# Delta projections of a trunk layer in seven half products for eight, with the preparation stage joined to them

## What was changed

- `prepare` and `delta_in` become one stage, `front`, with no barrier between them. The norm's scratch moves into the region that the delta tiles use later; the tokens are taken in another order, and the modulation is done in three pieces, which the beta projection follows piece by piece.
- k and q (first pair), then v and z (second pair), are projected together. For the latent tokens a pair is a 2x2 by 2x2 block product: two weight tiles and two halves of the channels against two halves of the channels and two halves of the tokens. It takes seven products of four matmuls where it took eight. The sums of tokens are made once, on VectorE, three of them (x1, x2, x3) held over `oT` and over the quarter x12 of `hT`; the sums of weights are made on GpSimd, four 128x512 operations for a pair, eight for a head. VectorE adds six 128x512 PSUM tiles for a head (`combine`). The context chunk of k and v stays as it was.
- The convolution writes straight to `cT` in five pieces for a head; the silu is in place. All four heads are written out without loops.
- In `delta`, GpSimd puts back the quarter of `hT` that x3 replaced.
- In `qkv` the `rot` matmul goes: VectorE transposes the normed tile in 32x32 blocks, multiplies its halves crosswise by a table that is laid out to match, and transposes back. PSUM banks of the projections go from three to five.
- In `branches` the early taps of a channel group are split, six and six.

```diff
-        t2 = k.sb(st, "sined", [P, 512])
+        qT32, sined = k.sb(st, "qn_turned", [P, 512]), k.sb(st, "sined", [P, 512])
+        t2 = k.sb(st, "sined_back", [P, 512])
+
+        def halves(t, i):
+
+            return t.rearrange("p (b u n) -> p b u n", u=2, n=16)[:, :, i, :]
...
-        p_q = [k.ps(st, f"p_q{i}", [P, 512]) for i in range(3)]
+        NB = 5
+        p_q = [k.ps(st, f"p_q{i}", [P, 512]) for i in range(NB)]
         p_s = [k.ps(st, f"p_s{i}", [P, 512]) for i in range(2)]
-        p_r = [k.ps(st, f"p_r{i}", [P, 512]) for i in range(2)]
 
...
-                def turn(m):
-                    r = turn_of(m)
-                    if r is not None:
-                        after(pe, "normed", m)
-                        after(pe, "sined", r - 2)
-                        nc.tensor.matmul(p_r[r % 2][:, :], k.c("rot"), qn[r % 2][:, :], start=True, stop=True) \
-                            .then_inc(s("turned"), 1)
...
                 def rotate(m):
                     r = turn_of(m)
                     if r is not None:
                         which, at, size, pos = PARTS[m % NP]
-                        after(dve, "turned", r)
+                        after(dve, "normed", m)
+                        ch.run(nc.vector.transpose(qT32[:, :], qn[r % 2][:, :]))
+                        nc.vector.tensor_tensor(halves(sined[:, :], 0), halves(qT32[:, :], 1),
+                                                halves(rope[:, 1, pos:pos + 512], 0), ALU.mult)
+                        ch.run(nc.vector.tensor_tensor(halves(sined[:, :], 1), halves(qT32[:, :], 0),
+                                                       halves(rope[:, 1, pos:pos + 512], 1), ALU.mult))
                         after(dve, "roped", r - 1)
-                        nc.vector.tensor_tensor(t2[:, :], p_r[r % 2][:, :], rope[:, 1, pos:pos + 512], ALU.mult) \
-                            .then_inc(s("sined"), 1)
-                        after(dve, "sined", r)
+                        ch.run(nc.vector.transpose(t2[:, :], sined[:, :]))
                         after(dve, "cosed", r)
                         full, off = (k.kT, CTX) if which else (k.qT, 0)
                         nc.vector.tensor_tensor(full[:, m // NP, off + pos:off + pos + 512], t1[r % 2][:, :], t2[:, :],
...
+    HK, H = KD // 2, SEQ // 2
+    RAW_CTX, RAW_LOW, RAW_HIGH = [slice(to, to + size) for _, size, to in CHUNKS]
+    SPLIT = LAT + H - 2
+    Q, K, V = 0, 1, 2
+    ROW_FROM = {K: 0, Q: LAT}
+    FOLD = [(3, 428), (2, 512)]
+    BETA = [CHUNKS[1], CHUNKS[0], CHUNKS[2]]
+    PAIRS = [(0, 1, 2, 3), (4, 3, 1, 2)]
+    per = {"load_w0": 1, "load_w1": 1, "load_w2": 1, "load_w3": 1, "part": 16, "copied": 9, "combined": 6,
+           "key_sums": 4, "value_sums": 4, "z_sigmoid": 2, "z_done": 2, "convolved": 5, "sigmoid": 4, "silu": 4,
+           "squared": 2, "summed": 2, "rooted": 2, "inverted": 2, "spread": 2, "scaled": 2}
     with ExitStack() as st:
...
+                for i, (at, size, _) in enumerate(BETA):
                     for c in range(KD // 4):
                         for j in range(4):
+                            if 4 * c + j < BY_ACT:
+                                modulated_by_act(pe, i, 4 * c + j)
+                            else:
+                                modulated_by_dve(pe, i, 4 * c + j)
                             last = nc.tensor.matmul(p_w[i][32 * j:32 * j + 32, 0:size], w16[:, 4 * c + j, :],
                                                     k.hT[:, 4 * c + j, at:at + size], start=(c == 0),
                                                     stop=(c == KD // 4 - 1))
                     last.then_inc(s("beta_rows"), 1)
                 for t in range(TOK // P):
...
+                    def product(b, weights, x, start):
+
+                        for c in range(HK):
+                            last = nc.tensor.matmul(p_w[b], weights[:, c, :], x[:, c, :], start=(start and c == 0),
+                                                    stop=(c == HK - 1), skip_group_check=True)
+                        last.then_inc(s("part"), 1)
+
+                    def context(b, n):
+                        for c in range(KD):
+                            last = nc.tensor.matmul(p_w[b][:, 0:CTX], w[n][:, c, :], k.hT[:, c, 0:CTX], start=(c == 0),
+                                                    stop=(c == KD - 1))
+                        last.then_inc(s("part"), 1)
 
...
+                    a, b, c, x = PAIRS[0]
+                    ps.after("load_w1")
+                    ps.after_last("copied", 4)
+                    ps.after_last("rooted")
+                    product(a, low(w[1]), x11, True)
+                    ps.after_last("combined", 4)
+                    product(b, high(w[1]), x21, True)
+                    ps.after_last("combined", 3)
+                    context(x, 1)
+                    ps.after("copied", 0)
+                    ps.after("key_sums", 1)
+                    pe.wait_ge(s("x_summed"), 2)
+                    product(a, ws2, x2, False)
+                    ps.after_last("copied", 6)
+                    product(c, ws1, x1, True)
+                    ps.after("copied", 3)
+                    ps.after("key_sums", 3)
+                    product(c, high(w[1]), x22, False)
+                    ps.after("load_w0")
+                    ps.after("copied", 2)
+                    ps.after("key_sums", 2)
+                    pe.wait_ge(s("x_summed"), 3)
+                    product(a, low(w[0]), x3, False)
+                    ps.after("combined", 2)
+                    pe.wait_ge(s("x_summed"), 4)
+                    product(a, high(w[0]), x4, False)
+
+                    a, b, c, x = PAIRS[1]
+                    ps.after("load_w2")
+                    ps.after_last("z_done")
+                    product(a, low(w[2]), x11, True)
+                    ps.after("copied", 1)
+                    product(b, high(w[2]), x21, True)
                     sum_squares(0)
                     if last_head:
-                        pe.wait_ge(s("decay_ready"), 1)
-                        for d in range(2):
-                            last = nc.tensor.matmul(p_s[0:TOK // P * 8, 512 + P * d:512 + P * d + P],
-                                                    k.g[:, :, :].rearrange("p t n -> p (t n)"), k.c(f"cum{d}"),
-                                                    start=True, stop=True)
-                        last.then_inc(s("decay_summed"), 1)
-                    project(2, 0)
+                        decay_sums()
+                    ps.after("combined", 1)
+                    context(x, 2)
+                    ps.after("copied", 5)
+                    ps.after("value_sums", 1)
+                    product(a, ws2, x2, False)
                     sum_squares(1)
-                    project(3, 1)
-
-                with pe.Fori(0, HEADS - 1) as it:
-                    head(it, False)
-                head(HEADS - 1, True)
+                    spread(0)
+                    ps.after("combined", 0)
+                    product(c, ws1, x1, True)
+                    ps.after("copied", 8)
+                    ps.after("value_sums", 3)
+                    product(c, high(w[2]), x22, False)
+                    spread(1)
+                    ps.after("load_w3")
+                    ps.after("copied", 7)
+                    ps.after("value_sums", 2)
+                    product(a, low(w[3]), x3, False)
+                    ps.after("combined", 5)
+                    product(a, high(w[3]), x4, False)
+
...
+                def sums(ps, name, w0, w1):
+
+                    a11, a21, a22 = low(w0), low(w1), high(w1)
+                    nc.gpsimd.tensor_tensor(ws1[:, :, :], a21, a22, ALU.add).then_inc(s(name), 1)
+                    ps.after(name, 0)
+                    nc.gpsimd.tensor_tensor(ws2[:, :, :], ws1[:, :, :], a11, ALU.subtract).then_inc(s(name), 1)
+                    nc.gpsimd.tensor_tensor(a21, a11, a21, ALU.subtract).then_inc(s(name), 1)
+                    ps.after(name, 2)
+
+                def last_sum(ps, name, w0, part):
+
+                    ps.after("part", part)
+                    nc.gpsimd.tensor_tensor(high(w0), high(w0), ws2[:, :, :], ALU.subtract).then_inc(s(name), 1)
+                    ps.after(name, 3)
+
+                def key_sums(ps):
+                    ps.after("load_w1")
+                    ps.after("load_w0")
+                    sums(ps, "key_sums", w[1], w[0])
+
+                def head(it, last_head):
+                    ps = Head(s, pool, it, per)
+
+                    def silu(i, n, lo, hi):
+                        ps.after("sigmoid", i)
+                        row = conv_row(it, n, lo, hi)
+                        nc.gpsimd.tensor_tensor(row, row, sig[:, lo:hi], ALU.mult).then_inc(s("silu"), 1)
+
+                    last_sum(ps, "key_sums", w[1], 2)
+                    ps.after("load_w2")
+                    ps.after("load_w3")
+                    ps.after("part", 4)
```

(155 more changed lines are left out.)

650 lines of the change are left out of this document (289 added, 361 removed).

## The program it belongs to

```python
# h: 256 context and 1024 latent tokens, 1024 channels, float32, normed and modulated
p = h @ w_in                     # delta columns: per head q, k, v, z of 128 channels each (q, z: latent tokens alone)

# delta branch, per head (gdn_prepare): q, k, v through a 5-tap depthwise conv and silu
qkv = jax.nn.silu(depthwise_conv(cols[..., :3 * C_WIDTH], conv_w))
q = l2_normalize(q) * (C_HEAD_DIM ** -0.5)
k = l2_normalize(k)
beta = jax.nn.sigmoid(cols[..., o:o + 2 * C_HEADS])
g = -jnp.exp(a_log) * jax.nn.softplus(a + dt_bias)
# z (latent tokens only) goes into the gate: silu(z)

# attention branch (diff_attn_branch), per head: q, k normed, latent ones turned by
def rope_rotate(x, cos, sin):
    x1, x2 = jnp.split(x, 2, axis=-1)
    return jnp.concatenate([x1 * cos - x2 * sin, x2 * cos + x1 * sin], axis=-1)
```

## Baseline

| what | value |
|---|---|
| median of three runs | 2692.24 us (2688.21 to 2695.15) |
| profiled execution, its time | 2688.99 us |
| its span in the profile | 2687.1 us, mean granted TensorE clock 0.966 |
| TensorE matmul (PE) busy | 2490.5 us, 93% of the span |
| VectorE busy | 1245.7 us, 46% |
| window 40 to 60 us: PE busy, granted clock | 12.84 us, 0.59 |
| window 0 to 50 us: DMA share, GB/s | 0.96, 337 |
| window 60 to 70 us: PE busy, granted clock | 7.65 us, 0.59 |
| window 340 to 360 us (start of `delta`): PE busy, granted clock | 9.96 us, 0.62 |
| VectorE transpose of 128x256 (line 2905), mean of one | 445 ns |
| PE wait for all in 620 to 850 us, the longest | 1.9 us |

### Its profile

The page is one execution under the profiler, slowest core; times in us unless marked ns, Lnnn a source line. Parts: engine busy times, 40 slices in busy tenths (PEclk is TensorE's granted clock), DMA queues, the critical chain, the costliest instruction groups (busy, mean ns, idle before and its releaser), DMA issues. The chain is left out here.

```text
span 2687.1 us, 55812 instructions
## 1 busy us (share of the span) xinstructions
PE 2490.5 (93%) x23143; PEld 1315.8 (49%) x23143; DVE 1245.7 (46%) x2253; ACT 576.6 (21%) x1130; POOL 567.0 (21%) x758
## 2 busy tenths in 40 slices
PE   5999968888999799889999999998899999999996
PEld 3444457776444477534444444444444443343342
DVE  4444456664882588456773321246323232222231
ACT  3333223222111477511111121033000000000000
POOL 0011145552210100121110111000233332322332
PEclk8999968999999899999999999999899999999998
DMA  7011010000100000211333331152669899868633
GB/s 251 24 31 31 17 43 12 19 20 27 62 16 0 16 1 1 54 34 29 89 87 86 94 118 39 60 203 86 235 244 395 330 376 397 306 241 310 213 88 82
DMA packets 198525, 320.35 MB, mean 119 GB/s; under 512 B 13600, under 2 KB 135943, under 8 KB 198119
## 3 DMA queue, kind: packets, MB, share of 16 engines
q1 hardware_dynamic: 183175, 294.11, 30.4%
q0 software_dynamic: 15168, 23.60, 4.0%
HBM read 299.63 MB, written 22.50 MB: 120 GB/s over the span
## 5 line engine op out<-in xcount | busy, mean ns | idle before, releaser
L1090 PE MATMUL p_w<-hT,w_c 128*128 128x512 f32 (+1 forms) x640 | 251.8, 552 | 0.0
L2905 DVE STREAM_TRANSPOSE rows_turned<-rows 128x256 f32<-128x256 f32 x74 | 33.0, 445 | 450.8 <-PE p_gate_up L3022 450.8
L3022 PE MATMUL p_gate_up<-region,rowsT 128*32 128x512 f32 x1688 | 189.6, 592 | 2.7 <-DMA region<-in_w_up 2.7
L3059 ACT ACTIVATE sigmoid<-p_gate_up 128x256 f32<-128x256 f32 x73 | 28.1, 385 | 740.3 <-PE p_gate_up L3022 740.3
L1090 PEld LDWEIGHTS p_w<-hT,w_c 128*128 128x128 f32 x640 | 120.2, 190 | 128.4 <-issue 117.5
L2379 DVE SCALAR_TENSOR_TENSOR region<-gated,taps,region 128x1024 f32<-128x1024 f32 x120 | 156.9, 1307 | 3.8
L3022 PE MATMUL p_gate_up<-hT,rowsT 128*32 128x512 f32 x1232 | 144.7, 608 | 9.4 <-DVEq L3064 3.9
L2991 POOL DMA_INDIRECT sum_rows<-y,rows_to_add x73 | 117.6, 1611 | 151.3 <-DVE y L3086 144.5
L2147 PE MATMUL p_part<-hT,w_gate 128*128 128x512 f32 x288 | 128.1, 594 | 0.0
L946 DVE TENSOR_REDUCE part_max<-p_scores 128x1 f32<-128x512 f32 (+3 forms) x128 | 105.2, 822 | 36.9 <-PE p_scores L810 32.2
L3022 PEld LDWEIGHTS p_gate_up<-region,rowsT 128*32 128x32 f32 x1688 | 59.6, 110 | 117.7 <-issue 111.1
(11 more groups left out here) (446 smaller groups left out, 4375.9 us busy)
## 6 DMA issues: line engine op xcount, KB each, us to landing
region<-in_w_down SPq DMA_DIRECT2D x48, 512.0 KB
region<-in_w_gate SPq DMA_DIRECT2D x42, 512.0 KB
region<-in_w_up SPq DMA_DIRECT2D x42, 512.0 KB
hT<-in_w_gate SPq DMA_DIRECT2D x35, 512.0 KB
hT<-in_w_up SPq DMA_DIRECT2D x35, 512.0 KB
w_b<-in_w_mod SPq DMA_DIRECT2D x32, 512.0 KB
hT<-in_w_down SPq DMA_DIRECT2D x30, 512.0 KB
w_unit<-in_w_gate SPq DMA_DIRECT2D x27, 512.0 KB
```

The lines of the kernel that those rows point to most:

```text
L1090: last = nc.tensor.matmul(p_w[i % 5][:, 0:size], w[n][:, c, :], k.hT[:, c, at:at + size], start=(c == 0), stop=(c == KD - 1))
L2905: nc.vector.transpose(k.xm[:, :, :].rearrange("p c t -> p (c t)"), k.xg[:, :]).then_inc(s("x_taken"), 1)
L3022: last = nc.tensor.matmul(p_gu[part, :].rearrange("p (m c r) -> p m c r", m=2, r=BLK), xT[:, c, :], unit[:, :, j], start=(c == 0), stop=(c ...
L3059: nc.scalar.activation(sg[:, :], p_gu[:, 0:W], ACT.Sigmoid).then_inc(s("sigmoid"), 1)
```

## Expected

The prediction took TensorE as the bound where the change acts. Its terms, 22 (seven products) + 6 (join) + 12 (rotation) - 1 (repair) = 39 us saved, gave 2653 us, range 2636 to 2676 us.

## Timing with the edit

Run time went down by 1.6%.

The kernel after takes 2645.98 us (median of four runs, 2643.74 to 2650.82) against 2690.22 us for the kernel before on the same chips: a ratio of 0.9838, 95% interval 0.9814 to 0.9861. It is faster by 1.6%, about 44 us. The two profiled executions span 2687.1 us and 2649.0 us, 38.1 us apart.

A forecast was written before the change was run, and what follows sets the result against it.

The forecast's parts named there:

- TensorE bounds where the change acts: 100 to 320 us and 700 to 780 us: TensorE busy without a gap at full clock, so matmul time removed shortens the kernel.
- Seven for eight gives 28 us, 6 us of it lost to stalls: Delta projections, 251.8 us: a ninth of the matmul work goes, 28 us; stalls of 1 to 2 us a head; net 22 us.
- the gross term: Delta projections: 28 us of matmul time saved by dropping 8 of 72 wide matmuls a head, before stalls.
- The join gives 6 us: Between norm and projections: saving some of TensorE's 8.6 us barrier wait and the tail around it, against token sums, 6 us.
- The rotation keeps 12 of 16.3 us: Attention's projections (`qkv`): rotation matmuls of 16.3 us go, VectorE gains about 27 us of work, 12 us is kept.
- The split taps give nothing: Early convolution taps in `branches`: splitting them was forecast to change the time by nothing.
- The repair of the quarter costs 1 us: Recurrence (`delta`): GpSimd's restoring of x12 was forecast to cost perhaps 1 us.
- The way to the other side: Front and attention's projections: VectorE and GpSimd become the bound, TensorE waits 10 us a head and 15 us; 2704 us; slower: 0.05.

## Review

### Why the prediction was right in sum and wrong in its terms

The cause of the outcome: TensorE bounds the kernel, and the change takes time off it in three stages that stand one after another. In the two profiled executions 15.4 us come from the joined front with seven products, 15.0 us from the split of the early taps in `branches`, and 7.0 us from the rotation without matmuls in `qkv`; together 37.4 of the 38.1 us between them, and 44 us by the medians (2690.22 to 2645.98 us). With the split taps alone the kernel took 2672.33 us against 2691.18 us, and the stage was 15.4 us shorter; with the old rotation put back the `qkv` stage was 7.0 us longer; with the old front put back the recurrence began 12.3 us later. Over all traces the front is worth 11 to 16 us.

I had forecast 2653 us with 2636 to 2676 us as range, from net 22 us for the seven products, 6 us for the join, 12 us for the rotation, less 1 us for the repair of the tokens' quarter in the recurrence, and nothing for the taps. The direction and the sum hold, the sum by luck: two terms were too large, one was too small and one was missed.

- **TensorE bounds where the change acts**: right. It was busy without a gap in the projections and in the middle of `qkv`, and what left it came off the time.
- **Seven for eight gives 28 us, 6 us of it lost to stalls**: the gross term was right, the stalls were mis-sized. The projections go from 266.5 us to 259.9 us: 6.6 us net for four heads, not 22 us. I had expected the stalls in the chain of helpers, silu, squares, weight sums, and there is one of 1.4 us. The others are at the handover of a PSUM bank: four times in a head TensorE's next product adds into the bank that ScalarE is just copying (0.60 us) or VectorE still has to add (0.69 us), and at one of the four VectorE comes 0.9 us late, from a convolution that it does between two additions. That is 15.4 us of waits, and by estimate, from the 20.8 us below less these waits, about 0.25 us more for each of the 16 times that TensorE starts again, 4 us. With two products of each pair exchanged, so that one other product stands between, and both additions ahead of the convolution, all these waits went: the projections took 239.1 us with the same work on every engine, 20.8 us less, and the recurrence began 19.7 us earlier. Against the kernel before that is 27.4 us, the whole of the gross term. The Trainium skill, "Perfetto Trace Analysis", section Matmuls, says that independent matmul groups should rotate through PSUM banks so that one group's evacuation overlaps the next one's matmuls. The trace agrees: at four places in a head two products in a row go to one bank with a copy or an addition between them, and 20.8 us hang on it.
- **The join gives 6 us**: about right, and rather low. The projections begin at 63.0 us after and at 72.0 us before in the two profiled executions, 9 us apart; two further runs with the old stages began them at 69.2 and 68.9 us, two with the joined one at 62.8 and 61.8 us, so 6 to 10 us. The barrier wait of 8.6 us, which each trace with the old stages has, stands in none with the joined one. No run joined the stages without the seven products; the two are told apart by the traces alone.
- **The rotation keeps 12 of 16.3 us**: too much. First, 16.3 us is the sum of the rows' busy time, which overlaps at the edges; products of four matmuls of this size follow each other 3.43 us apart, so one holds TensorE for 0.86 us and 16 for 13.7 us, and with VectorE relieved of 26.7 us of other work the stage took 216.4 us, 13.7 us under the 230.1 us of before. Second, VectorE's extra work was sized well (133.4 to 160.4 us, 27 us), but where it bites was not seen: VectorE falls behind, ScalarE stands 14.2 us in order behind it, and TensorE waits 3.5 us for a square. Five banks don't help, as the queue that blocks is ScalarE's. Third, in the kernel after a half-speed stretch follows; the same stage with the old front ahead of it, with the wait and without the stretch, took 220.2 us. So 13.7 - 3.5 - 2.9 = 7.3 us, against 7.0 us measured. The page "TensorE: Matmul & The Clock Gate" of the Trainium skill, section What's actually happening, says that activity is what releases the throttle; the traces agree in that the clock fell behind a wait, and show that a wait of 3.5 us does not always do it.
- **The split taps give nothing**: wrong, and this is the missed term. The trace of before had it: three waits of TensorE for VectorE, 12.6 us together, in the first part of `branches`. Twelve taps of VectorE, 17.7 us in one stretch, stood with two additions of 0.69 us between the bank that let VectorE go and the one that TensorE waited for, 19.1 us in all, and TensorE had only four products, about 13.7 us, of other work meanwhile: the difference, 5.4 us, is its wait of 5.5 us. With six taps (7.9 us) there VectorE needs 9.3 us, and the waits went, and with them the slower matmuls behind two of them: the mean of the 24 matmul records at that place fell from 756 to 592 ns, their busy time from 14.4 to 10.8 us. In the kernel before the granted clock was 0.72 and 0.68 in the stretches behind the waits of 4.0 and 5.5 us (1180 to 1186 us and 1212 to 1217 us), and 1.00 behind the one of 3.1 us. The step that failed is "the split taps nothing": it set no row of `branches` against a diff of constants.
- **The repair of the quarter costs 1 us**: nothing to be seen; the recurrence went from 314.4 to 314.8 us. It varies by far more between runs, as below.
- **The way to the other side**, VectorE and GpSimd as the new bound with waits of 10 us a head in the front and 15 us in `qkv`, 2704 us: it did not come. The waits were 15.4 us at the handovers in all four heads and 3.5 us in `qkv`. The figure of 2704 us does not follow from its own terms either: 55 us of waits against the gross gain of 49 us give 2698 us, against the net gain of 39 us 2708 us.

The forecast was near by luck: the missed 15 us, and 3 us more from the join, stood against 15 us that the seven products lost and 5 us that the rotation lost. What stays open: the medians say 44 us where the stages sum to 38 us; the spread of the runs (2643.74 to 2650.82 us after, 2685.52 to 2695.15 us before) covers the difference.

### What to carry to other kernels

When products are made short and added up in PSUM, lay out the order so that another bank's product stands between a bank's copy or addition and the next product into it, and let the helper do the addition before its longer work; here that was worth 21 us of TensorE's time, three times what the seven-for-eight form gave without it. Before work is moved to an engine with idle time, ask what else stands in order behind that engine: 27 us on VectorE stopped ScalarE's queue, and through it TensorE. And read the waits of every stage that a diff touches, one line of constants too.

### What the runs showed of the hardware that was not expected

- The recurrence is the same code in all traces, but for GpSimd's repair of the tokens' quarter where the front is joined, and took 314.4, 314.8, 319.3, 319.9, 320.3, 322.6 and 322.8 us in the seven of them. TensorE has short gaps there, and the granted clock over the stage lay between 0.86 and 0.91, lowest in one of the longest and highest in one of the shortest. A gain ahead of such a stage can be partly given back in a single execution; what sets which of the two levels is granted when was not found.
- The last addition of the rotation, the same 128x512 operation on tiles in SBUF, took 1121 ns in the kernel before and 692 ns after. The groups of VectorE in `qkv`, before and then after:

```profile
L703 DVE TENSOR_TENSOR region<-cosed,sined 128x512 f32<-128x512 f32 x16 | 17.9, 1121 | 0.6
```

```profile
L470 DVE TENSOR_TENSOR region<-cosed,sined_back 128x512 f32<-128x512 f32 x16 | 11.1, 692 | 0.6
```

GpSimd's multiplication for the same tile (1.27 us) starts right behind the norm: before, 0.68 us of VectorE's work lay between the norm and the addition, after it is 2.9 us (701 + 839 + 680 + 711 ns), so it is over by then. But the loss has only moved, to the two half products of 128x256 that now run beside GpSimd. Each of them took between 0.41 and 1.49 us in the kernel after (ns, least, median and most):

```profile
L462 DVE TENSOR_TENSOR sined<-qn_turned,rope x16: 424/977/984, 669.7 to 817.7; 128x256 f32<-128x256 f32 x16
L464 DVE TENSOR_TENSOR sined<-qn_turned,rope x16: 409/414/1486, 670.6 to 818.0; 128x256 f32<-128x256 f32 x16
```

The first took 0.98 us in the twelve cases where GpSimd's multiplication stood beside it and 0.42 us in the four where none did; the second took 1.48 us in the four cases where another multiplication of GpSimd stood beside it and 0.41 us in the others. At 0.42 us each the 32 would take 13.4 us instead of 24.3 us, so by this estimate 11 us are lost there against the 6.8 us won at the addition. The Trainium skill, "SBUF — State Buffer", section Who interferes with whom, says that a VectorE instruction with two inputs in SBUF contends with a GpSimd instruction that reads SBUF; these rows agree with it, though no run here took GpSimd's work away to show it.
